# Decoder layer on eight cores: four equal blocks in the second FFN, one transpose and one weight load moved

## What was changed

It has three parts. The second FFN's blocks have 11, 11, 11 and 11 chunks in place of 12, 11, 11 and 10; its buffers in SBUF are laid out anew for that, the first FFN keeps its blocks. The transpose of the halo tile comes behind the first two query products instead of the first, and ScalarE evicts the second query product before it applies the affine step to the halo. GpSimd issues the input weights of conv chunk 7 once chunk 5's store to DRAM has landed, where it waited for the shifted copies that follow that store.

```diff
-BLOCKS = [12, 11, 11, 10]
-BLOCK0 = [0, 12, 23, 34]
 ...
-    def __init__(self, f, groups, tiles, last_tiles, first_units):
+    def __init__(self, f, groups, tiles, last_tiles, first_units, blocks):
+        self.blocks = blocks
+        self.block0 = [sum(blocks[:i]) for i in range(4)]
 ...
 FFN1 = Feed(1, ...
+            [12, 11, 11, 10])
+FFN2 = Feed(2, [(0, 512), (512, 512)], list(range(1, 9)), list(range(1, 9)), [(0, 0), (1, 0), (0, 1), (1, 1)],
+            [11, 11, 11, 11])
 ...
-        hT2 = sb("hT2", [128, 12, TOWN], BF16, at["Y"])
-        dr2 = sb("dring2", [128, 3, 12, 512], BF16, at["Y"] + 24576)
-        dl2 = sb("dlast2", [128, 4, 10, 512], BF16, at["Y"] + 24576)
-        sil2 = sb("sil2", [128, 3, 512], F32, at["Y"] + 65536)
-        rowG2 = sb("rowG2", [128, D], F32, at["Y"] + 71680)
+        hT2 = sb("hT2", [128, 11, TOWN], BF16, at["Y"])
+        dr2 = sb("dring2", [128, 3, 11, 512], BF16, at["Y"] + 22528)
+        dl2 = sb("dlast2", [128, 4, 11, 512], BF16, at["Y"] + 22528)
+        sil2 = sb("sil2", [128, 3, 512], F32, at["Y"] + 67584)
+        rowG2 = sb("rowG2", [128, D], F32, at["Y"] + 73728)
 ...
             q_group(0, 0, 0)
+            q_group(1, 0, 1)
             turn(1, 0)
-            q_group(1, 0, 1)
             q_group(0, 1, 0)
             q_group(1, 1, 1)
 ...
             ev_q(0, 0)
+            ev_q(1, 0)
             affine(1, 0, xb, 0, C_LN1G, C_LN1B)
-            ev_q(1, 0)
 ...
                     if g == 0 and 1 <= c <= 6:
-                        POOL.wait_ge(h4_in[(c - 1) % 2], (c - 1, 1))
+                        if c == 6:
+                            POOL.wait_ge(scr_in[1], (5, 1))
+                        else:
+                            POOL.wait_ge(h4_in[(c - 1) % 2], (c - 1, 1))
                         load(("cg", c + 1)); load(("ca", c + 1))
```

More of the change, by code:

```diff
@@ L82, in block_of @@
     def block_of(self, j):
-        return max(b for b in range(4) if BLOCK0[b] <= j)
+        return max(b for b in range(4) if self.block0[b] <= j)
     def in_block(self, fb):
@@ L89 @@
 FFN1 = Feed(1, [(0, 384), (384, 384), (768, 384)], list(range(9)), list(range(1, 9)) + [0],
-            [(0, 0), (1, 0), (0, 1), (1, 1), (2, 0), (2, 1), (0, 2), (1, 2), (2, 2)])
-FFN2 = Feed(2, [(0, 512), (512, 512)], list(range(1, 9)), list(range(1, 9)), [(0, 0), (1, 0), (0, 1), (1, 1)])
+            [(0, 0), (1, 0), (0, 1), (1, 1), (2, 0), (2, 1), (0, 2), (1, 2), (2, 2)],
+            [12, 11, 11, 10])
+FFN2 = Feed(2, [(0, 512), (512, 512)], list(range(1, 9)), list(range(1, 9)), [(0, 0), (1, 0), (0, 1), (1, 1)],
+            [11, 11, 11, 11])
 NB = 32
@@ L345, in down_group @@
             def down_group(F, fb, q, t, nbank):
-                nb = BLOCKS[fb]
+                nb = F.blocks[fb]
                 last = fb == 3
@@ L354, in down_group @@
                     if c >= nb - 2:
-                        PE.wait_ge(prod, (F.f, BLOCK0[fb] + c, len(F.groups) - 1))
+                        PE.wait_ge(prod, (F.f, F.block0[fb] + c, len(F.groups) - 1))
                     i = e.matmul(bank[b][:, :], hT[F.f][:, c, col:col + 128], w[:, c, :], start=(c == 0), stop=(c == nb - 1))
@@ L378, in ffn @@
                         ffn_group(F, "up", j, g)
-                    PE.wait_ge(prod, (F.f, BLOCK0[fb] + BLOCKS[fb] - 3, len(F.groups) - 1))
+                    PE.wait_ge(prod, (F.f, F.block0[fb] + F.blocks[fb] - 3, len(F.groups) - 1))
                     if fb < 3:
@@ L800, in products @@
                     t0, w = F.groups[g]
-                    c = j - BLOCK0[F.block_of(j)]
+                    c = j - F.block0[F.block_of(j)]
                     DVE.wait_ge(silu, ("gate", F.f, j, g))
@@ L1167, in load_down @@
             def load_down(F, fb, q):
-                nb, c0 = BLOCKS[fb], BLOCK0[fb]
+                nb, c0 = F.blocks[fb], F.block0[fb]
                 last = fb == 3
@@ L1182, in ffn @@
                 for fb in range(4):
-                    for j in range(BLOCK0[fb], BLOCK0[fb] + BLOCKS[fb]):
+                    for j in range(F.block0[fb], F.block0[fb] + F.blocks[fb]):
                         if j >= loaded:
                             load(("gate", F.f, j)); load(("up", F.f, j))
-                        c = j - BLOCK0[fb]
+                        c = j - F.block0[fb]
                         if c in ((3, 5, 7) if fb == 3 else (4, 6, 8)):
@@ L1190, in ffn @@
                             load_down(F, fb, 3)
-                    loaded = BLOCK0[fb] + BLOCKS[fb]
+                    loaded = F.block0[fb] + F.blocks[fb]
                     if fb < 3:
```

## The program it belongs to

```
x = layer_norm(ALPHA*x + 0.5*swiglu_ffn(x, ffn1...))        # D_FF = 5632 = 44 chunks of 128
u = x @ w_in + b_in                                          # q | k | v | conv a | conv gate
q, k, v, conv_in = split(u)
attn_out = sliding_window_attention_with_sinks(q, k, v, sinks)   # 16 heads, 2 kv heads, window 128
conv_out = conformer_conv_group(conv_in, ...)  # GLU, causal depthwise conv of 31 taps, LN, silu
x = layer_norm(ALPHA*x + concat(attn_out, conv_out) @ w_out + b_out)
x = layer_norm(ALPHA*x + 0.5*swiglu_ffn(x, ffn2...))
# swiglu_ffn: (silu(x @ w_gate) * (x @ w_up)) @ w_down
```

## The kernel as it stood

| What | Before |
|---|---|
| measured, median of two runs | 2399.28 us |
| the profiled execution: its own time | 2399.57 us |
| its span on the slowest core (core 6) | 2398.5 us |
| spans of the eight cores | 2392.3 to 2398.5 us |
| TensorE busy | 2334.5 us (97%) |
| VectorE, ScalarE, GpSimd busy | 712.1, 421.2, 176.0 us |
| chain that ended last, TensorE's share | 87% |
| DMA, mean rate | 88 GB/s |

### One profiled run, no edit

The page is one execution under the profiler, slowest core; times in us unless marked ns, Lnnn a source line. Parts: engine busy times, 40 slices in busy tenths (PEclk is TensorE's granted clock), DMA queues, the critical chain, the costliest instruction groups (busy, mean ns, idle before and its releaser), DMA issues.

```text
span 2398.5 us, 33280 instructions; the slowest of 8 cores (2392.3 to 2398.5 us)
## 1 busy us (share of the span) xinstructions
PE 2334.5 (97%) x13113; PEld 1203.3 (50%) x13256; DVE 712.1 (30%) x1368; ACT 421.2 (18%) x1032; POOL 176.0 (7%) x305
## 2 busy tenths in 40 slices
PE   7999999999999999999989999999999999999997
PEld 3665456545664566545555445444444444444443
DVE  0111211121112211478775545342201220121128
ACT  0000000000000000455655425000000000000013
POOL 1000000000000000000022300100000000000000
PEclk9999999999999999999999999999999999999999
DMA  8895047512752177115346661874067317623723
GB/s 138 158 175 117 8 63 115 88 26 36 118 90 48 19 111 108 29 59 131 62 106 123 122 150 49 127 114 98 9 107 116 60 22 125 102 42 53 128 51 138
DMA packets 50553, 212.15 MB, mean 88 GB/s; under 512 B 5728, under 2 KB 8800, under 8 KB 42336
## 3 DMA queue, kind: packets, MB, share of 16 engines
q0 software_dynamic: 37872, 165.30, 43.1%
q1 hardware_dynamic: 12528, 44.70, 5.7%
HBM read 360.51 MB, written 14.75 MB: 156 GB/s over the span
## 4 chain that ended last, share of the span: by engine, by line
PE 87%; DVE 4%; ACT 3%; DMA 3%; issue 2%; POOL 0%; SPq 0%; DVEq 0%; ACTq 0%; POOLq 0%
PE ps L340 53%; PE ps L356 24%; PE ps L565 4%; PE ps L436 2%; PE ps L531 1%; DMA H<-scr 1%; ACT xb L654 1%; DVE stt L952 1%; DMA wring<-w1u 1%; ACT junk L645 1%; ACT e L693 1%; PE ps L401 1%; DMA scr<-hch 1%; DVE s L967 0%; PE ps L522 0%
## 5 line engine op out<-in xcount | busy, mean ns | idle before, releaser
L340 PE MATMUL ps<-xg,wring 128*128 128x384 bf16 x4016 | 655.4, 327 | 2.1 <-DMA wring<-w1u 2.1
L340 PE MATMUL ps<-M,wring 128*128 128x512 bf16 x2759 | 605.6, 379 | 3.0
L340 PEld LDWEIGHTS ps<-xg,wring 128*128 128x128 bf16 x4016 | 393.4, 98 | 263.8 <-issue 4.8
L356 PE MATMUL ps<-dring,hT 128*128 128x512 bf16 x2265 | 497.0, 379 | 2.5
L804 DVE TENSOR_TENSOR hT<-sil,ps 128x384 bf16<-128x384 f32 (+1 forms) x220 | 133.8, 608 | 1128.1 <-PE ps L340 1114.1
L340 PEld LDWEIGHTS ps<-M,wring 128*128 128x128 bf16 x2816 | 275.4, 98 | 331.8
L636 ACT ACTIVATE sil<-ps 128x384 f32<-128x384 f32 (+1 forms) x220 | 117.4, 533 | 1662.4 <-PE ps L340 1641.7
L356 PEld LDWEIGHTS ps<-dring,hT 128*128 128x128 bf16 x2312 | 226.3, 98 | 272.4
L821 DVE SCALAR_TENSOR_TENSOR r<-ps,r 128x512 f32<-128x512 f32 x272 | 186.4, 690 | 374.0 <-PE ps L356 373.5
L356 PE MATMUL ps<-dlast,hT 128*128 128x512 bf16 x664 | 146.6, 379 | 0.8
L531 PE MATMUL ps<-xb,wring 128*128 128x352 bf16 x768 | 120.5, 315 | 1.0 <-DMA wring<-win 0.8
(11 more groups left out here) (126 smaller groups left out, 1078.3 us busy)
## 6 DMA issues: line engine op xcount, KB each, us to landing
wring<-w2g POOLq DMA_DIRECT2D x44, 512.0 KB, 6.3
wring<-w2u POOLq DMA_DIRECT2D x44, 512.0 KB, 6.6
wring<-w1g POOLq DMA_DIRECT2D x43, 512.0 KB, 5.1
wring<-w1u POOLq DMA_DIRECT2D x43, 512.0 KB, 7.2
wring<-win POOLq DMA_DIRECT2D x26, 512.0 KB, 6.6
dring<-w1d POOLq DMA_DIRECT2D x8, 1408.0 KB, 16.7
dring<-w2d POOLq DMA_DIRECT2D x8, 1408.0 KB, 16.1
r<-xr SPq DMA_DIRECT2D x9, 1024.0 KB, 7.1
```

Source lines behind the costliest of these rows:

```text
L340: i = e.matmul(bank[b][:, 0:n], w[:, k, :], ffn_input(F, g, k), start=(k == 0), stop=(k == KC - 1))
L356: i = e.matmul(bank[b][:, :], hT[F.f][:, c, col:col + 128], w[:, c, :], start=(c == 0), stop=(c == nb - 1))
```

## A guess before measuring

TensorE was taken to bound the kernel, busy for 2334.5 of 2398.5 us. Sum: 2399.3 - 3.0 (halo wait) - 1.5 (clock) - 0.8 (chunk 7's weights) = 2394.0 us; predicted 2394.2 us, range 2391.5 to 2397.8 us.

## On the chip

New time over old: 0.9969, so close to no change.

The changed kernel takes 0.9969 of the time before, with a 95% interval of 0.9958 to 0.9980. Against 2399.28 us that is 2399.28 x 0.9969 = 2391.8 us, 7.4 us less. Executions in which the clock of a whole die was disturbed are left out of every ratio and every median here. The difference is well under 2%, but clear of zero: the interval is a gain of 4.8 to 10.1 us.

What follows compares the result with a forecast made beforehand.

Steps and rivals of the forecast that it cites:

- The wait for VectorE's normalised rows: At the halo, TensorE stands for 3.0 us; a query product of about 3.6 us fills it, so about 3.0 us come off.
- The clock behind the gap: After the halo's idle stretch, lower clock loses about 1.3 us and 0.4 us; some 1.5 us expected back, less on other cores.
- That the attention keeps the gain: In the attention after the halo: gain kept, as VectorE idles 3.67 us before its first score and its query evictions come earlier.
- The weights of conv chunk 7: At conv chunk 7, TensorE's 0.8 us wait for input weights goes, since GpSimd no longer waits 1.39 us for shifted copies.
- The equal blocks: In the second FFN: no change to the count of matmuls, the last down products or the vector tail; given 0.
- The feared wait for the eleventh chunk of the last block: In the second FFN's last block: that chunk's weights queue behind the fourth slice of down weights, possibly costing 5 us.
- The earlier load of chunk 7's weights: In the convolution: chunk 7's earlier loads slow the shifted copies of chunk 5, possibly costing 3 us.
- the strongest way to the other side: Last-block weights and shifted copies cost 5 and 3 us, halo gain partly lost to VectorE: about 2404 us; no separate chance.

## Review

### Why the prediction had the direction right and the size too small

**The main cause** of the 7.4 us is the halo's transpose, moved behind the second query product. With only this part undone the kernel took 0.9993 of the time before (0.9981 to 1.0005), with everything 0.9969 (0.9958 to 0.9980), a difference of 5.8 of the 7.4 us, uncertain by some 4 us. With only this part done the kernel took 2394.8 us, 4.5 us less than before, and its eight cores ended 4.0 us earlier on the mean. So it carries 4 to 6 of the 7.4 us. The wait for VectorE's normalised rows, 3.0 us, is gone on every core, and with it 0.3 us for their second half.

**The clock behind the gap** was put at 1.5 us on the slowest core and less on others, from a granted clock of 0.75 and 0.58 over 4.7 us. That was sound. With the gap filled by 14 unused matmuls, the granted clock stayed at 1.00, 47 query matmuls took 10.31 us in place of 11.89, and the stretch from first query to first value product took 18.1 us on all cores, in place of up to 19.8 on six of them: 1.7 us there, 1.2 us on the mean of the eight. Of the two levels, 1.2 and 2.4 GHz, TensorE was on the lower for a few microseconds on those six cores after it had stood idle. On the other two it stayed on the upper, though they had the same gap, and without the gap it did so on all eight. The Trainium skill, "TensorE: Matmul & The Clock Gate", section "Part 1: The HAM clock gate", says that the half clock is the resting state and that activity releases it; the traces agree, with matmuls granted 0.50 to 0.58 on six cores behind the gap and 1.00 on all eight without it. Gap and clock together were forecast as 4.5 us; the query stage fell from 19.4 to 14.7 us, 4.6 us on the mean. That this fits so closely is partly luck: the gap was worth 3.4 us and not 3.0, the clock 1.2 us on the mean and not 1.5.

**That the attention keeps the gain** held: the first scores and all that follows up to conv chunk 6 start 4.3 to 5.2 us earlier, on the mean of the cores. VectorE had stood idle for 3.67 us before the first score, and its query evictions also came earlier. Now it takes the first score without a pause, at 1093.03 us, right behind a memset that it began at 1092.90 us, so that slack is used up:

```profile
1092.90 0.07 DVE L1030 MEMSET hch<- 128x4 bf16 x2
1093.03 1.29 DVE L969 SCALAR_TENSOR_TENSOR s<-ps,msk_sb 128x512 f32<-128x512 f32 x2
```

**The weights of conv chunk 7**, which GpSimd now loads without waiting for the shifted copies, were priced at 0.8 us, the wait of the slowest core. This is the step that failed: the term was mis-sized by nearly half. The eight cores of the kernel before waited between 0 and 2.4 us for input weights there, 1.1 us on the mean, and the mean time from the first product of conv chunk 6 to the second group of chunk 7 fell from 23.13 to 21.65 us, 1.5 us. It fell as far, to 21.8, with this part alone, and with the halo's part alone it stayed at 23.6: the wait for the weights is then 1.6 us on the mean, up to 3.1. The load was late by a different amount on each core, and the slowest core is another one in other executions.

**The equal blocks** were given 0, and brought 0: the second FFN took 912.2 us in every kernel, with them or without, and alone they measured 0.9997 (0.9983 to 1.0011). The feared wait for the eleventh chunk of the last block does not exist; the last 108 us of TensorE's work run without a break. The earlier load of chunk 7's weights did not slow the shifted copies by 3 us either: TensorE waited for them 4.3 us on the mean before, 4.3 us with that load alone and 4.6 us after the full change. So the strongest way to the other side, down weights and shifted copies costing 8 us, did not come.

**The sum** was 2394.0 us from 5.3 us of gain. Measured were 7.4 us, with an interval of 4.8 to 10.1 us; the forecast of 2394.2 us lies just inside its slow end, and the measured 2391.8 us lies at the fast edge of the stated range, which began at 2391.5 us. The profiled execution took 2391.49 us. On the mean span the gain was 7.2 us, 1.9 us more than the sum. Of these 1.9 us the weights explain 0.7 and the query stage 0.1. The other 1.1 us lies in stages that had no term in the sum, 0.5 of it between chunk 7 and the second FFN. There TensorE's wait for VectorE's sums fell from 0.7 to 0.1 us on the mean (0 to 2.1 us by core before, 0 to 0.6 after). Stretches of lower clock later in the kernel cost less, too: worked out from their lengths and levels in the traces, and called an estimate, at most 5.0 us on the mean core before and 4.1 us after. That rest isn't settled: the same estimate gives 4.3 to 4.7 us in the runs with parts of the change, and the stages there scatter by several tenths.

### What to carry to other kernels

Look for a wait of TensorE that sits between two pieces of work that do not depend on each other, and price it as the idle time plus the low clock behind it; here 3.4 us on every core and 1.4 to 1.7 us on six of eight, for moving one line on TensorE and one on ScalarE. Read the granted clock of the microseconds behind each such gap, on all cores. Price a wait for a DMA by the mean of all cores, not by the slowest core's: here 0.8 us on that core, 1.1 us on the mean, and 1.5 us gained. And don't count a gain ahead of a stage of chained copies before the stages behind it show it: 1.2 us won with filler matmuls were lost again there.

### What the runs showed that was not expected

On one chip the kernel before, and two of the kernels that kept the gap at the halo, fell to a granted clock of 0.81, always two neighbouring cores together, and took 2413 to 2421 us. In the two traces that show it, it began at 1076 to 1077 us and lasted 161 to 162 us on each of the six cores. Counted in pairs of cores by their mean clock, it was 24 of 68 pairs in the kernel before, 13 of 36 with chunk 7's weights alone and 14 of 32 with the blocks alone; 31 of 34 executions had at least one such pair. With the halo's transpose moved it was 0 of 12 pairs in three executions (2394.6 to 2395.6 us), and with the gap filled 0 of 4 pairs in one (2400.2 us). On two other sets of executions, on other chips or at other times, the same kernel before ran at 2397 to 2403 us without such a phase.

The runs suggest that the gap at the halo sets this off on a chip that is prone to it, and that removing a gap of 3 us can be worth 20 us there. How it does so is not shown. Standing idle, falling to half speed and rising again is not enough: core 6 of the kernel with the halo's part alone, on the same chip, did that later and stayed at 1.00 behind it.

```profile
1223.00:1227.20 4.20, 0.74 (x8) 0.99 0.98 227
1227.20:1230.60 3.40, 3.40 (x25) 0.50 0.13 33
1230.70:1300.00 69.30, 66.47 (x687) 1.00 0.60 120
```

Nor is the fall to half speed needed: core 1 of the kernel with chunk 7's weights alone had the gap, kept 1.00 behind it, and fell to 0.81 at 1076 us all the same. The timed run with the filled gap landed on a chip without the phase, so whether the filler alone avoids it rests on one execution and stays open.

The Trainium skill, "TensorE: Matmul & The Clock Gate", section "Seeing it yourself", tells of a peak-current limiter that holds a whole die at 13/16 of the clock, 81.2%, while three or more of its cores run dense matmuls. The level agrees with the 0.81 of the rows. The extent does not: here it held pairs of cores, for 161 us, and with all eight cores in dense matmuls the mean granted clock of a whole execution was 0.993 to 0.998 on the others. The profiled execution of the kernel before has a short spell of it as well, on all four cores of one die, 4 to 7, for 5.5 to 6.1 us from 1376 to 1378 us on; in the one after the change it is two cores, for 4.9 us. This is core 6 of before:

```profile
1376.00:1381.40 5.40, 5.40 (x22) 0.81 1.04 218
```
